# Sparse expert rows of an output stage: order of the gathers on GpSimd, row buffers, fold, and order of the last chunks

## The diff under test

Gathers: the first three rows come ahead of the spilled values, then 8 coefficients, then behind each row two coefficients (rows 3 to 10) or one. There are six row buffers in place of five (the sixth in `hid`), and the rows are added from output tile 6 on, over 53 tiles. The fold stands one tile later, at the tile behind the last low half. At the last hidden tile gelu and its product come ahead of the halves. In the last two output tiles the high halves of both come ahead of the low halves of both within a chunk; chunks 0 to 3 are turned behind chunks 4 and 5, and the first two residual pieces stand behind the sums of chunks 5 and 6.

```diff
-FIRST_ROWS, ROWS_OVER = 5, 54
+FIRST_ROWS, ROWS_OVER = 6, 53
-FOLDED = EXPERT_PAIRS - 3
-ROW_BUFS = 5
-HID_ROWS = {3: 3, 4: 6}
+FOLDED = EXPERT_PAIRS - 2
+ROW_BUFS = 6
+HID_ROWS = {3: 3, 4: 6, 5: 8}
...
-    row_bufs = [m.gathered[:, n, :] for n in range(3)] + [hid_at(0, D), hid_at(D, D)]
+    row_bufs = [m.gathered[:, n, :] for n in range(3)] + [hid_at(n * D, D) for n in range(3)]
...
-            pool.wait_ge(tile_used, first + EXPERT_PAIRS)
-            hidden_values(0)
-            for r in range(SLOTS):
-                if r % COEF_BATCH == 3 and r // COEF_BATCH + 1 < SLOTS // COEF_BATCH:
-                    hidden_values(r // COEF_BATCH + 1)
-                if r == SLOTS // 2:
-                    ln_load(2 * layer + 1)
...
+            pool.wait_ge(tile_used, first + EXPERT_PAIRS)
+            for r in range(3):
+                row(r)
+            for b in range(2):
+                pool.wait_ge(spilled[b], 16 * (SETS // 2) * (layer + 1))
+            hidden_values(0, COEF_BATCH)
+            values = COEF_BATCH
+            for r in range(3, SLOTS):
+                row(r)
+                hidden_values(values, 2 if r < 11 else 1)
+                values += 2 if r < 11 else 1
+                if r == SLOTS // 2:
+                    ln_load(2 * layer + 1)
...
                 for c in range(KD):
-                    for o in final:
-                        k = tile + EXPERT_PAIRS + o
+                    for o, k in final:
                         if c == 0:
                             pe.wait_ge(hi_ready, k + 1)
                             pe.wait_ge(c_lo_ready, p0 + o + 1)
                         sums(o, c, hi_of(k), False)
+                    for o, k in final:
                         if c == 0:
                             wait_lo(pe, k)
                         last = sums(o, c, lo_of(k), True)
...
-                    if c >= 4:
-                        turn_sums(c - 4)
-                for c in range(KD - 4, KD):
-                    turn_sums(c)
+                    if c in (4, 5):
+                        turn_sums(2 * c - 8)
+                        turn_sums(2 * c - 7)
+                    if c == KD - 1:
+                        turn_sums(4)
+                        turn_sums(5)
+                turn_sums(6)
+                turn_sums(7)
...
+                if q == EXPERT_PAIRS - 1:
+                    gelu(q)
                 if q < TRIPLE - 3:
                     split_hi(tile + q + 3)
                 elif q > TRIPLE - 3 and q < 2 * EXPERT_PAIRS - 2:
                     split_hi(tile + q + 2)
-                if q < EXPERT_PAIRS:
+                if q < EXPERT_PAIRS - 1:
                     gelu(q)
...
+                if q == EXPERT_PAIRS - 1:
+                    weigh(q)
                 if q + 2 not in LO_BY_POOL and q < 2 * EXPERT_PAIRS - 2:
                     split_lo(tile + q + 2)
-                if q < EXPERT_PAIRS:
+                if q < EXPERT_PAIRS - 1:
...
                 V.tensor_tensor(turned[:, c, :], psum[OUT_BANKS[c]][:, 0:DENSE], low_sums[:, c, :], ALU.add).then_inc(chunk_summed, 1)
-            for t in range(TT):
-                expert_residual(layer, t, 0)
+                if c in (5, 6):
+                    expert_residual(layer, c - 5, 0)
```

More of the change, by code:

```diff
@@ L1847, in peer_layer, with hidden_values, row @@
                         weigh(g + HOT)
[L1849 to L1857, removed]
-            pool.wait_ge(tile_used, first + EXPERT_PAIRS)
-            hidden_values(0)
-            for r in range(SLOTS):
-                if r % COEF_BATCH == 3 and r // COEF_BATCH + 1 < SLOTS // COEF_BATCH:
-                    hidden_values(r // COEF_BATCH + 1)
-                if r == SLOTS // 2:
-                    ln_load(2 * layer + 1)
+            def hidden_values(first_slot, n):
+                for e in range(first_slot, min(first_slot + n, SLOTS)):
+                    pool.indirect_dma_start(coef[:, e:e + 1], None, all_hidden,
+                                            bass.IndirectOffsetOnAxis(hid_index[:, e:e + 1], 0)).then_inc(coef_loaded[e // COEF_BATCH], 16)
+            def row(r):
                 if r in HID_ROWS:
@@ L1870, in peer_layer @@
                                         bass.IndirectOffsetOnAxis(row_index[:, r:r + 1], 0)).then_inc(row_loaded[r % ROW_BUFS], 16)
+            pool.wait_ge(index_ready, layer + 1)
+            pool.wait_ge(tile_used, first + EXPERT_PAIRS)
[11 more added lines that the diff above has]
+                    ln_load(2 * layer + 1)
             pool.wait_ge(row_used, SLOTS * (layer + 1))
@@ L2422, in last_outputs @@
             def last_outputs():
-                final = EXPERT_PAIRS - 2, EXPERT_PAIRS - 1
+                final = [(o, tile + EXPERT_PAIRS + o) for o in (EXPERT_PAIRS - 2, EXPERT_PAIRS - 1)]
                 for c in range(KD):
-                    for o in final:
-                        k = tile + EXPERT_PAIRS + o
+                    for o, k in final:
                         if c == 0:
@@ L2436, in last_outputs @@
                             last.then_inc(tile_used, 1)
-                        elif o == final[1]:
-                            last.then_inc(chunk_done, 1)
-                    if c >= 4:
-                        turn_sums(c - 4)
-                for c in range(KD - 4, KD):
-                    turn_sums(c)
+                    if c < KD - 1:
+                        last.then_inc(chunk_done, 1)
+                    if c in (4, 5):
[6 more added lines that the diff above has]
+                turn_sums(7)
             mm(psum[7][:, 0:16], ident, ident[:, 0:16], start=True, stop=True)
```

## The computation

```python
def peer_ffn(x, w_q, sub_keys, exp_u, exp_v):      # x: 256 tokens x 1024
    ...                                            # 8 heads choose 16 of 16384 experts for each token
    idx = jnp.take_along_axis(cand_i, pos, axis=-1)
    gate = jax.nn.softmax(best_s, axis=-1)
    def block(args):
        xb, ib, gb = args
        h = jax.nn.gelu(jnp.einsum('md,mkd->mk', xb, exp_u[ib]).astype(F32), approximate=False)
        coef = (gb * h).astype(xb.dtype)
        return jnp.einsum('mk,mkd->md', coef, exp_v[ib])
```

## Where the time went without the edit

| what | value |
|---|---|
| time, median of 3 runs (lowest, highest) | 3095.77 us (3094.12, 3095.85) |
| the profiled execution: time, span | 3100.8 us, 3099.0 us |
| TensorE busy, granted clock over the span | 2985.8 us (96%), 0.987 |
| VectorE, ScalarE, GpSimd busy | 2163.4, 1503.8, 918.0 us |
| first output stage, 1855 to 2200 us: TensorE's waits for w_lo of L2903 | 21.5 us in 6 |
| coefficient gathers (L1852), 128 in all | mean 1581 ns on GpSimd, 0.30 us idle between two |
| granted clock 2840 to 2880 us, 2880 to 2920 us | 0.91, 1.00 |
| sixteen low-half matmuls (L2395) at 2799.25, at 2941.08 us | 2.03 us each |
| the same sixteen at 2873.02, at 3011.33 us, behind 5.18 and 5.65 us of idle time | 3.73 us each |
| first coefficient gather, first row gather, last row gather of the second layer begin at | 2754.91, 2768.34, 3034.24 us |

### Its profile

One profiled execution on the slowest core, in us unless ns is written; L12 is line 12 of the kernel. 1 busy time (PEld: TensorE's weight loads), 2 busy tenths in 40 slices (PEclk: granted clock), 3 DMA queues, 4 the chain that ended last, 5 costly groups with the idle time before them and its releaser, 6 DMA issues.

```text
span 3099.0 us, 51481 instructions
## 1 busy us (share of the span) xinstructions
PE 2985.8 (96%) x21428; PEld 2758.9 (89%) x21428; DVE 2163.4 (70%) x3161; ACT 1503.8 (49%) x1771; POOL 918.0 (30%) x520
## 2 busy tenths in 40 slices
PE   8999999999999999999999999999899999999987
PEld 8897889788978897888999999999679999999987
DVE  7876665587766656677946657887677756657877
ACT  7544464574444645734444444444355444444443
POOL 1000000000000000032865408773005756137771
PEclk9999999999999999999999999999999999999998
DMA  7554545545545554414543458988325544469884
GB/s 244 179 201 169 204 177 190 178 163 183 197 165 207 182 197 151 179 44 165 215 175 148 157 200 289 353 333 297 135 88 189 191 174 147 175 229 326 339 325 162
DMA packets 105586, 621.65 MB, mean 201 GB/s; under 512 B 16144, under 2 KB 16160, under 8 KB 41488
## 3 DMA queue, kind: packets, MB, share of 16 engines
q1 hardware_dynamic: 76176, 526.42, 47.1%
q0 software_dynamic: 29184, 92.00, 8.1%
HBM read 608.20 MB, written 9.44 MB: 199 GB/s over the span
## 4 chain that ended last, share of the span: by engine, by line
PE 36%; POOL 9%; DMA 4%; DVE 4%; issue 2%; ACT 1%; DVEq 0%; ACTq 0%; POOLq 0%
PE bank L2375 21%; POOL coef L1852 6%; PE bank L2395 5%; PE bank L2356 3%; DMA gathered<-weights,row_index 3%; POOL gathered L1869 1%; DVE w_lo L2903 1%; DVE gathered L3323 1%; DMA hid<-weights,row_index 1%; POOL hid L1869 1%; PE bank L2340 0%; PE bank L2314 0%; ACT w_hi L2575 0%; PE bank L1951 0%; PE bank L1956 0%
## 5 line engine op out<-in xcount | busy, mean ns | idle before, releaser
L2575 ACT ACTIVATE w_hi<-raw 128x2048 fp32r<-128x2048 f32 x291 | 556.0, 1911 | 339.5 <-PE bank L2375 281.1
L2903 DVE TENSOR_TENSOR w_lo<-raw,w_hi 128x2048 fp32r<-128x2048 f32 x222 | 508.1, 2289 | 247.1 <-ACT w_hi L2575 243.1
L1116 DVE TENSOR_TENSOR w_lo<-raw,w_hi 128x2048 fp32r<-128x2048 f32 x200 | 457.8, 2292 | 283.0 <-ACT w_hi L844 280.6
L844 ACT ACTIVATE w_hi<-raw 128x2048 fp32r<-128x2048 f32 x201 | 385.2, 1918 | 437.2 <-PE bank L554 249.6
L2375 PE MATMUL bank<-act_hi,w_hi 128*128 128x256 f32 x2048 | 483.4, 280 | 1.2 <-DVE hid L3281 1.2
L2375 PE MATMUL bank<-act_lo,w_hi 128*128 128x256 f32 x2048 | 482.9, 280 | 0.0
L2395 PE MATMUL bank<-c_split,w_hi 128*128 128x384 f32 x2048 | 398.9, 344 | 8.1 <-DVE hid L3281 4.6
L2375 PEld LDWEIGHTS bank<-act_hi,w_hi 128*128 128x128 f32 x2048 | 385.6, 188 | 1.5 <-issue 1.5
L2375 PEld LDWEIGHTS bank<-act_lo,w_hi 128*128 128x128 f32 x2048 | 385.7, 188 | 0.0
L1793 POOL TENSOR_TENSOR w_lo<-raw,w_hi 128x2048 fp32r<-128x2048 f32 x70 | 322.9, 4618 | 175.8 <-ACT w_hi L2575 175.8
L2395 PEld LDWEIGHTS bank<-c_split,w_hi 128*128 128x128 f32 x2048 | 361.1, 194 | 9.1 <-DVE hid L3281 5.2
(11 more groups left out here) (603 smaller groups left out, 5349.8 us busy)
## 6 DMA issues: line engine op xcount, KB each, us to landing
raw<-weights SPq DMA_DIRECT2D x492, 1024.0 KB
row<-rows POOLq DMA_DIRECT2D x36, 256.0 KB, 4.5
spill<-staged SPq DMA_DIRECT2D x32, 256.0 KB, 2.0
y<-w_pe POOLq DMA_DIRECT2D x2, 1024.0 KB, 5.2
ln_row_mix<-ln_rows POOLq DMA_DIRECT2D x4, 512.0 KB
hid<-keys POOLq DMA_DIRECT2D x2, 1024.0 KB, 6.5
coef<-spill,hid_index POOLq DMA_INDIRECT x128
ln_row_ffn<-ln_rows POOLq DMA_DIRECT2D x4, 512.0 KB
```

The costliest lines, as they stand in the source:

```text
L844: nc.scalar.activation(w_hi[:, k % SPLIT, :], raw[:, k % RAW, :], ACT.Copy).then_inc(hi_ready, 1)
L1116: nc.vector.tensor_tensor(w_lo[:, k % SPLIT, :], raw[:, k % RAW, :], w_hi[:, k % SPLIT, :].bitcast(F32), ALU.subtract).then_inc(lo_ready, 1)
L2575: A.activation(hi_of(k), raw[:, k % RAW, :], ACT.Copy).then_inc(hi_ready, 1)
L2903: V.tensor_tensor(lo_of(k), raw[:, k % RAW, :], hi_of(k).bitcast(F32), ALU.subtract).then_inc(lo_ready, 1)
```

## Forecast, written ahead of the run

TensorE was taken as nearly always fed, losing time to waits for VectorE's low halves. Gains of 36 + 4 + 5 = 45 us, less 3 for GpSimd, gave 3054 us, 8 in 10 between 3034 and 3080.

## Timing with the edit

The edit saved 1.5% of the run time.

| | before | after |
|---|---|---|
| time, median | 3095.81 us (3094.12 to 3102.46, 4 runs) | 3050.77 us (3044.60 to 3057.22, 4 runs) |
| ratio, 95% interval | | 0.9847 (0.9822 to 0.9872) |
| the profiled execution: time, span, granted clock | 3100.8, 3099.0 us, 0.987 | 3049.99, 3048.2 us, 0.992 |
| first output stage, first to last output matmul | 334.1 us | 309.8 us |
| second output stage, the same | 334.4 us | 311.8 us |

The change takes 45 us off the median and 50.8 us off the profiled span; the profiled execution of before lies 5 us above its median. Of the 50.8 us, 24.3 and 22.6 lie inside the two output stages. They begin with the first matmul of L2395 (L2402 after) and end with the last; both are read from the timelines.

A forecast was written before the change was run, and what follows sets the result against it.

The forecast's parts named there:

- a reserve of 3: Taken off the summed gain of 45 us for what GpSimd may lack, giving 3054 us.
- TensorE is bound by waits for low halves, which come from VectorE's waits for rows: Output stages: TensorE loses 22.7 us in the second layer, 19.7 of it behind VectorE's row waits of 20.1 and 13.2.
- Singly placed gathers and a sixth buffer take most of these stalls away: Row stream of the output stages: both gather changes together remove most stalls, about 15 us; no separate sizes given.
- 4 to 5 us of waits stay, 15 us per layer go: TensorE's low-half waits in each output stage: 4 to 5 us left per layer, about 15 us gone.
- The lower clock behind a stall gives 3 us more per layer: Passes behind long stalls run slow, a low pass 3.73 us in place of 2.03; some 3 us more per layer.
- the 36 us: Forecast gain in two layers from fewer low-half waits and fewer slow passes behind stalls.
- GpSimd is close to its limit: Output stages: a row with a coefficient costs GpSimd about 2 x 1.9 us; VectorE uses one row in 3.8 us.
- The forecast's case for a loss: Rows 3 to 10 cost 5.7 us each against 3.8, the stream never catches up: about 3108 us; slower 0.05.
- The ends: End of each output stage: 4 us in two layers from the last gelu, 5 us from fold and residual pieces.
- the earlier last gelu: Last hidden tile: takes away the 2.3 us wait for its product, 4 us in two layers with a little lost.
- the fold behind the last low half: End of the output stage: the last low half starts at about 3068.4, not 3069.67, 1.3 us.
- the earlier residual pieces: Last chunks: two of four pieces move earlier, so the piece at 3087.02 starts some 1.4 us earlier again.

## Afterwards

### Why the prediction was right, and where its terms were off

The prediction was 3054 us, from a sum of 45 us less a reserve of 3 for what GpSimd might lack; measured were 3050.77 us, 45 us less than before. Point by point:

- **TensorE is bound by waits for low halves, which come from VectorE's waits for rows: right.** In the two output stages the waits for low halves fell from 21.5 and 22.7 us to 7.8 and 8.2, and VectorE's waits for rows from 31.7 and 33.3 us to 18.0 and 14.2. With 56 of 64 coefficient gathers left out, the waits for low halves fell to 1.5 us in each stage. The main cause of the gain is this: before, GpSimd issued eight coefficient gathers in a row, about 15 to 17 us with no row gather in it, and a row then took some 5 us more until it could be added, while five buffers hold four rows ahead at 3.9 us each. Nine times in the two layers, each time at the first or second row behind such a block, VectorE ran dry for 4.9 to 7.0 us, and after each of these waits TensorE stood idle for 2.4 to 5.7 us.
- **"Singly placed gathers and a sixth buffer take most of these stalls away": right as a sum, wrong if read as two parts that add.** Either is enough. With blocks of eight and six buffers the kernel took 3051.05 us, with single gathers and five buffers 3050.12, with blocks of four and five buffers 3053.47; only blocks of eight with five buffers fell back, to 3089.93 us. The prediction gave no price for each part, and the runs show that no two prices would add up: the stall is the time of the block plus landing less the rows in hand. For the block before row 11 this estimate gives 17 + 5.5 - 4 x 3.9 = 7 us with five buffers and 3 us with six; VectorE waited 5.18 and 0.72 us. How much of such a wait reaches TensorE varies: with blocks of eight and six buffers one of 1.78 us left no idle time, and in the kernel after one of 1.39 us was followed by 0.56 us and one of 2.29 us by 0.28.
- **"4 to 5 us of waits stay, 15 us per layer go": too good.** Without the one before the last low half (1.5 and 1.1 us), 6.3 and 7.1 us stayed, and the waits fell from 18.5 and 19.7 us to that, 12.4 us per layer.
- **"The lower clock behind a stall gives 3 us more per layer": the mis-sized term, by half.** Between the second and the last two output tiles 20.3 and 18.6 us went, 38.9 in all, where 36 were forecast; 24.8 are waits, so some 14 us, 7 per layer, are passes that no longer ran slow. The kernel with 56 of 64 coefficient gathers left out, in which no row is waited for, takes 279.0 us for this stretch in either layer. By that the slow passes were 11.3 and 10.6 us before, and are 3.2 and 4.6 after. The forecast had counted the low pass behind a stall (3.73 in place of 2.03 us), and low passes gave 3.3 us per layer; the high passes behind them (3.45 in place of 2.97 us for one) gave 3.8 us more and were left out. In the stretch of a low pass of before that took 3.73 us (3011 to 3015 us) the granted clock was 0.50, the 1.2 GHz level; the engine had stood idle for 5.65 us ahead of it. The two errors, more waits gone than went and fewer slow passes gone than went, cancel in part: that the 36 us came so near is partly luck.
- **GpSimd is close to its limit: right.** The 128 coefficient gathers took 1604 ns each after, with 0.30 us between two, so 1.9 us each as forecast. With five buffers and 56 of 64 coefficient gathers left out in each layer the kernel took 3029.86 us, 21 us less than the kernel after. The forecast's case for a loss was that two coefficient gathers behind each of rows 3 to 10 slow the rows to one in 5.7 us against a need of 3.8, and that the rows never catch up; its 3108 us came without a sum. The first half came: these rows were gathered one in some 5.9 us, and the two longest stalls of the second layer are there, 1.71 and 4.77 us. The stream caught up afterwards, and the kernel didn't become slower.
- **The ends: mechanism right, size open.** The traces give 2.6 us per layer for the earlier last gelu (the second output tile begins 4.64 us after the first in place of 7.21), 1.3 us for the fold behind the last low half, and 1.7 us for the earlier residual pieces: 11 us, where 9 were forecast. In time the ends measured 6.1 us with the gathers of before and some 7 us with those of after, with several us of uncertainty on each.

What stays open: whether the last 20 us that the coefficient gathers still cost are GpSimd's issue time alone or also the landing of rows beside their many small packets (16,144 of less than 512 B in the whole run of after). With 56 of 64 left out rows were gathered some 14 us ahead of their use, so their landing times were never put to the test. Late landings do play a part in what is left after: row 12 of the second layer, which ended the wait ahead of the 4.77 us stall, was added 8.1 us after GpSimd was done with it, and row 33, behind a wait of 2.89 us, 11.0 us.

### What to carry to other kernels

Where one engine feeds another through buffers, write the balance down for the longest stretch in which the feeder does something else: that stretch, plus the time to landing, less the items in hand times the consumer's pace. What stalls the slack of the engine behind absorbs costs nothing, so two cures of one stall don't add, and the cheaper one (here a gather order, with no memory) will do. Work it out for the start as well, where fewer items are in hand than there are buffers. Count slow passes behind a stall with it: here they were worth more than half of what the waits were.

### What the runs showed of the hardware

A gather's time on GpSimd depends on what VectorE does. Alone it took 0.94 us. Of the 256 gathers of after, 198 ended 0.8 us after the end of one of VectorE's instructions of 1.2 us and more that they had met, and they took up to 3.1 us. In the timeline of after, 2876 to 2895 us:

```profile
2886.83 2.29 DVE L2916 TENSOR_TENSOR w_lo<-raw,w_hi 128x2048 fp32r<-128x2048 f32 x1
2888.04 1.89 POOL L1861 DMA_INDIRECT hid<-weights,row_index  x1 [0.30 <-issue]
...
2891.49 0.94 POOL L1861 DMA_INDIRECT gathered<-weights,row_index  x1 [0.30 <-issue]
```

The subtraction ends at 2889.12 and the gather at 2889.93; the one at 2891.49 meets nothing. So a gather is slow where VectorE is busy. The Trainium skill, page "SBUF — State Buffer", section "SBUF: two separate sides", says that VectorE and GpSimd share a pair of ports under an exclusive lock, and that a VectorE operation with two inputs in SBUF takes it against a GpSimd operation that reads SBUF. The subtraction has two inputs in SBUF and the gather reads its offsets there; that the gather ends only 0.81 us behind it agrees with that rule, though no run here shows that the lock is the cause. The same page of the Trainium skill, section "A bandwidth-pool intuition that's wrong (but worth ruling out)", tells of a DMA issued by GpSimd that was blocked until some 115 ns after the end of a VectorE copy; in this case the measured 0.81 us stands.

The end of a gather on GpSimd is not the landing of its row: VectorE, when it was waiting for the row, began 3.3 us later (row 3 of the second layer of before) up to over 13 us later (13.2 for row 33 of the first layer with single gathers and five buffers). The Trainium skill, page "Perfetto Trace Analysis", section "DMA Instruction — SWDGE (GPSIMD)", says that the profiler ends such an instruction with its last descriptor and not with the data; the trace agrees, as the two ends lie apart, with a median of 8.8 us from issue to landing for the rows in `gathered` after.
